# Mamba-2 scan: the sample chunk first on all partitions, the half states passed under the prompt chunks, the mask added on TensorE

## The diff under test

The scan becomes one loop of 23 iterations. Its 20 steps are 4 for the sample chunk, which now comes first, with heads 0 to 15 on partitions 0 to 63 and heads 16 to 31 on partitions 64 to 127, and 8 for each prompt chunk; the outputs of a step come three iterations after its differences. The causal mask is added in PSUM by one matmul of a rounded identity with a mask of 0 and -1e30 at the head of each step, in place of VectorE's minimum, and ScalarE takes the exponential from PSUM. The sample states pass as 16 halves of 512 KB, one an iteration from iteration 3 on: unit R reads a half state as the stationary operand against 8 columns of C (before, C was stationary and the state moved), GpSimd scales it, and the two S units add its sums, one matmul each. The prompt state is summed a group at a time (H), and the transposes, CB and B of the prompt chunks are spread over the iterations (XT, CB, BT) through four PSUM banks in rotation. The decay stage before it lays its small tables out for the two halves and makes the masks.

```diff
-assert MB_ACS % 8 == 0 and MB["EA"] % 8 == 0
+MB_XDW2 = MB_PICK + MH
+MB_MASK = MB_XDW2 + 1024
+assert MB_ACS % 8 == 0 and MB["EA"] % 8 == 0 and MB_MASK % 8 == 0
...
+            v.tensor_copy(eye_r, k.const("ident"))
+            v.tensor_scalar(mask_p, k.const("tril_p"), -NEG, NEG, ALU.mult, ALU.add)
+            v.tensor_scalar(mask_s, k.const("tril_s"), -NEG, NEG, ALU.mult, ALU.add)
...
+SCAN_ITERS = 23
+SCAN_EXTRA = {0: [("XT2", 0), ("XT2", 1), ("BC2", 0)], 1: [("CB", 0), ("BT", 0)], 2: [("XT", 0, 0), ("XT", 0, 1)],
+              3: [("XT", 0, 2)], 4: [("XT", 0, 3)], 7: [("H", 0, 0)], 8: [("H", 0, 1)], 9: [("XT", 1, 0), ("H", 0, 2)],
+              10: [("H", 0, 3), ("CB", 1)], 11: [("XT", 1, 1)], 12: [("BT", 1)], 13: [("XT", 1, 2)], 15: [("XT", 1, 3)],
+              17: [("H", 1, 0)], 19: [("H", 1, 1)], 21: [("H", 1, 2)], 22: [("H", 1, 3)]}
+SCAN_WEIGH = {3: (0, 0), 4: (0, 1), 5: (0, 2), 6: (0, 3), 10: (1, 0), 12: (1, 1), 14: (1, 2), 16: (1, 3)}
+
+
+def scan_units(it):
+
+    units = [("S", it - 4, i) for i in range(2) if 4 <= it < 20]
+    if 3 <= it < 19:
+        units.append(("R", it - 3))
+    return units + SCAN_EXTRA.get(it, [])
...
+            def load(j):
+                sp.dma_start(flat(HB[j % 4]), io["ssm"][j // 2][:, j % 2 * 1024:j % 2 * 1024 + 1024]).then_inc(state_in[j % 4], 16)
+
+            for j in range(4):
+                load(j)
+            for j in range(16):
+                sp.wait_ge(*vec_did.at("unit", ("S", j, 1)))
+                sp.dma_start(io["ssm_sample"][j // 2][:, j % 2 * 1024:j % 2 * 1024 + 1024], flat(HB[j % 4])).then_inc(state_out[j % 4], 16)
+                if 1 <= j < 13:
+                    sp.wait_ge(state_out[(j - 1) % 4], 16 * ((j - 1) // 4 + 1))
+                    load(j + 3)
...
+            def seg(n):
+                c, q = step(n)
+                if n >= 2:
+                    pe.wait_ge(*act_did.at("e", n - 2))
+                out = k.bank(2 + n % 2)
+                if c == 2:
+                    mm(out[:, 0:256], eye_r, mask_s.unsqueeze(1).to_broadcast([P, 4, 64]), start=True, stop=True)
+                    for i in range(4):
+                        for h in range(2):
+                            head = 16 * h + 4 * q + i
+                            ins = mm(out[half[h], 64 * i:64 * i + 64], pick[:, head:head + 1].bitcast(F32).to_broadcast([P, 64]),
+                                     ACS[:, smp].bitcast(F32), start=False, stop=True, skip_group_check=True)
+                else:
+                    mm(out, eye_r, mask_p.unsqueeze(1).to_broadcast([P, 4, P]), start=True, stop=True)
+                    for i in range(4):
+                        head = 4 * q + i
+                        ins = mm(out[:, i * P:i * P + P], pick[:, head:head + 1].to_broadcast([P, P]), ACS[:, tokens(c)],
+                                 start=False, stop=True, skip_group_check=True)
+                ins.then_inc(*pe_did.tick("seg", n))
...
+            def outputs(n):
+                c, q = step(n)
+                if n:
+                    pe.wait_ge(*vec_did.at("y", n - 1 if n <= 4 else n - 2))
+                if c == 2:
+                    pe.wait_ge(*vec_did.at("unit", ("XT2", q // 2)))
+                    pe.wait_ge(*pool_did.at("m", n))
+                    for i in range(4):
+                        for h in range(2):
+                            ins = mm(k.ps[half[i % 2], h, i // 2 * 64:i // 2 * 64 + 64], XDT2[half[h], 4 * q + i, :],
+                                     SEG[n % 4][half[h], 64 * i:64 * i + 64], start=True, stop=True)
+                else:
+                    pe.wait_ge(*vec_did.at("unit", ("XT", c, q // 2)))
+                    if c:
+                        pe.wait_ge(*act_did.at("unit", ("H", 0, q // 2)))
                         for i in range(2):
                             f = 2 * q + i
+                            mm(k.ps[:, n % 2, 256 + i * P:256 + i * P + P], flat(HT)[:, f * P:(f + 1) * P], XBC[:, 20 + q // 2, tokens(c)],
                                start=True, stop=True)
+                    pe.wait_ge(*pool_did.at("m", n))
                     for i in range(4):
+                        ins = mm(k.ps[half[i % 2], n % 2, i // 2 * P:i // 2 * P + P], XDT[:, 4 * q + i, :], SEG[n % 4][:, i * P:i * P + P],
                                  start=True, stop=True)
+                ins.then_inc(*pe_did.tick("y", n))
...
+            def unit(u):
+                n, out = unit_no[u], k.bank(bank_of(u))
+                if n >= 4:
+                    pe.wait_ge(*(act_did if copied(plan[n - 4]) else vec_did).at("unit", plan[n - 4]))
...
+                elif u[0] == "H":
+                    _, c, g = u
+                    pe.wait_ge(*pool_did.at("xdw", c, g))
+                    pe.wait_ge(*act_did.at("unit", ("BT", c)))
+                    ins = mm(out, BT[:, g, :], flat(XDW)[:, 512 * g:512 * g + 512], start=True, stop=True)
+                elif u[0] == "R":
+                    b, h = u[1] // 2, u[1] % 2
+                    pe.wait_ge(state_in[u[1] % 4], 16 * (u[1] // 4 + 1))
+                    for a in range(8):
+                        ins = mm(out[:, TS * a:TS * a + TS], flat(HB[u[1] % 4])[:, a * P:a * P + P],
+                                 XBC[:, 20 + 2 * h + a // 4, TP + TS * b:TP + TS * b + TS], start=True, stop=True)
+                else:
+                    b, h = u[1] // 2, u[1] % 2
+                    rows = slice(64 * h + 32 * (b // 4), 64 * h + 32 * (b // 4) + 32)
+                    pe.wait_ge(*pool_did.at("xdw2"))
+                    pe.wait_ge(*vec_did.at("bm", b % 4))
+                    ins = mm(out, BM[b % 4][rows, u[2], :], flat(XDW2)[rows, 512 * u[2]:512 * u[2] + 512], start=True, stop=True)
+                ins.then_inc(*pe_did.tick("unit", u))
+
+            for it in range(SCAN_ITERS):
+                if it < 20:
+                    seg(it)
+                if it >= 3:
+                    outputs(it - 3)
+                for u in scan_units(it):
+                    unit(u)
...
+                        col = 32 * c + 4 * q + i
+                        ins = s.activation(SEG[it % 4][:, w * i:w * i + w], k.ps[:, 2 + it % 2, w * i:w * i + w], ACT.Exp, bias=TN[:, col:col + 1])
+                    ins.then_inc(*act_did.tick("e", it))
...
+            for it in range(SCAN_ITERS):
+                if it < 20:
+                    c, q = step(it)
+                    pool.wait_ge(*act_did.at("e", it))
+                    if c == 2:
+                        pool.wait_ge(*act_did.at("unit", ("BC2", 0)))
+                        m = SEG[it % 4][:, 0:256].rearrange("p (a b) -> p a b", a=4)
+                        other = bcm(BC2[:, 256 + 64 * (q // 2):320 + 64 * (q // 2)], 4)
+                    else:
+                        pool.wait_ge(*act_did.at("unit", ("CB", c)))
+                        m = SEG[it % 4].rearrange("p (a b) -> p a b", a=4)
+                        other = bcm(CB[c][:, q // 2, :], 4)
+                    g_.tensor_tensor(m, m, other, ALU.mult).then_inc(*pool_did.tick("m", it))
...
+                if 3 <= it < 19:
+                    j = it - 3
+                    pool.wait_ge(*pe_did.at("unit", ("R", j)))
+                    g_.tensor_tensor(HB[j % 4], HB[j % 4], bc(EE[:, 2 + j // 2, 16 * (j % 2):16 * (j % 2) + 16], 64), ALU.mult)\
+                        .then_inc(*pool_did.tick("hb", j))
...
+                elif u[0] == "R":
+                    b, fs = u[1] // 2, slice(8 * (u[1] % 2), 8 * (u[1] % 2) + 8)
+                    here = Y[:, fs, TP + TS * b:TP + TS * b + TS]
+                    vec.wait_ge(*pe_did.at("unit", u))
+                    ins = v.tensor_tensor(here, here, src[:, 0:64].rearrange("p (a t) -> p a t", a=8), ALU.mult)
+                else:
+                    part = flat(HB[u[1] % 4])[:, 512 * u[2]:512 * u[2] + 512]
+                    vec.wait_ge(*pool_did.at("hb", u[1]))
+                    vec.wait_ge(*pe_did.at("unit", u))
+                    ins = v.tensor_tensor(part, part, src, ALU.add)
+                ins.then_inc(*vec_did.tick("unit", u))
...
-            def sums_of(pair, g):
-                u = 4 * pair + g
-                if u >= 3:
-                    pe.wait_ge(*vec_did.at("HB", 2 * ((u - 3) // 4) + 1, (u - 3) % 4))
-                for i in range(2):
-                    r = slice(32 * i, 32 * i + 32)
-                    ins = mm(k.bank(sums[u % 3 * 2 + i]), BM[pair % 2][r, g, :], flat(XDW)[r, 512 * g:512 * (g + 1)],
-                             start=True, stop=True)
-                ins.then_inc(*pe_did.tick("hb", pair, g))
-
-            for pair in range(NB // 2):
-                reads(2 * pair)
-                reads(2 * pair + 1)
-                pe.wait_ge(*vec_did.at("bm", pair))
-                for g in range(4):
-                    sums_of(pair, g)
...
-                    v.tensor_tensor(two(SEG[q % 4][0:n, :, 0:n]),
```

(220 more changed lines are left out.)

109 lines of the change are left out of this document (23 added, 86 removed).

## The computation

```python
# prompt: b = 1, t = 256, chunk = 128, h0 = 0;  sample: b = 8, t = 8, chunk = 8, h0 = state_ssm
# 32 heads of 64 in 4 groups (r = 8 heads each), state of 128 per head
def step(h, inp):
    x_q, dt_q, b_q, c_q = inp
    acum = jnp.cumsum(dt_q * a_gr, axis=1)
    seg = acum[:, :, None] - acum[:, None, :]
    lmat = jnp.exp(jnp.where(causal, seg, -jnp.inf))
    xdt = x_q * dt_q[..., None]
    cb = jnp.einsum('bign,bjgn->bijg', c_q, b_q)
    y = jnp.einsum('bijgr,bjgrp->bigrp', cb[..., None] * lmat, xdt)
    y = y + jnp.einsum('bign,bgrpn->bigrp', c_q, h) * jnp.exp(acum)[..., None]
    to_end = jnp.exp(acum[:, -1:] - acum)
    h = h * jnp.exp(acum[:, -1])[..., None, None] \
        + jnp.einsum('bjgn,bjgrp->bgrpn', b_q, xdt * to_end[..., None])
    return h, y
...
y = y + d_skip.astype(F32)[:, None] * xs.astype(F32)
```

## The kernel as it stood

| what | before |
|---|---|
| median of 3 runs | 2649.55 us (2643.4 to 2651.14) |
| profiled execution, its own time | 2643.5 us |
| its span | 2641.6 us |
| TensorE busy | 2399.9 us, 91% of the span |
| VectorE busy | 1516.9 us, 57% |
| ScalarE busy | 1042.8 us, 39% |
| GpSimd busy | 199.1 us, 8% |
| mean granted TensorE clock | 0.921 |

### Profiler output for the unedited kernel

One profiled execution on the slowest core, in us unless ns is written; L12 is line 12 of the kernel. 1 busy time (PEld: TensorE's weight loads), 2 busy tenths in 40 slices (PEclk: granted clock), 3 DMA queues, 4 the chain that ended last, 5 costly groups with the idle time before them and its releaser, 6 DMA issues. The chain is left out here.

```text
span 2641.6 us, 48594 instructions
## 1 busy us (share of the span) xinstructions
PE 2399.9 (91%) x20945; PEld 2159.0 (82%) x20945; DVE 1516.9 (57%) x2465; ACT 1042.8 (39%) x1823; POOL 199.1 (8%) x218
## 2 busy tenths in 40 slices
PE   5989999998789999899989977599997989989999
PEld 5789779997557888799989953299997678959998
DVE  6765456544256777556444965556546495455643
ACT  3633145433335444345334641234433523324432
POOL 0000210000010000010000135110000000021000
PEclk8999899998879999899999966599998899979999
DMA  4220024444111222034434413333443220013442
GB/s 163 102 91 4 38 96 148 155 145 174 38 40 41 81 81 80 30 131 153 151 116 160 144 69 113 142 128 141 147 151 106 96 96 35 8 65 128 145 159 100
DMA packets 44565, 276.77 MB, mean 105 GB/s; under 512 B 5264, under 2 KB 5296, under 8 KB 14144
## 3 DMA queue, kind: packets, MB, share of 16 engines
q1 hardware_dynamic: 44112, 273.03, 29.2%
q0 software_dynamic: 240, 0.64, 0.1%
HBM read 257.40 MB, written 16.24 MB: 104 GB/s over the span
## 5 line engine op out<-in xcount | busy, mean ns | idle before, releaser
L340 PE MATMUL banks<-rounded,rounded 128*128 128x320 f32 x3184 | 1005.3, 316 | 81.8 <-DVE rounded L805 28.4
L341 PE MATMUL banks<-rounded,rounded 128*128 128x320 f32 x3184 | 996.2, 313 | 0.0
L342 PE MATMUL banks<-rounded,rounded 128*128 128x320 f32 x3184 | 995.9, 313 | 0.0
L330 DVE TENSOR_TENSOR rounded<-weight_ring,rounded 128x1024 fp32r<-128x1024 f32 x398 | 486.3, 1224 | 471.6 <-ACT rounded L323 471.5
L340 PEld LDWEIGHTS banks<-rounded,rounded 128*128 128x128 f32 x3184 | 609.2, 191 | 98.3 <-DVE rounded L805 29.7
L341 PEld LDWEIGHTS banks<-rounded,rounded 128*128 128x128 f32 x3184 | 610.5, 192 | 1.0 <-issue 0.2
L342 PEld LDWEIGHTS banks<-rounded,rounded 128*128 128x128 f32 x3184 | 609.4, 191 | 0.0
L323 ACT ACTIVATE rounded<-weight_ring 128x1024 fp32r<-128x1024 f32 x398 | 419.3, 1057 | 401.7 <-PE banks L342 371.8
L573 ACT ACTIVATE arena<-banks 128x320 f32<-128x320 f32 x128 | 55.9, 437 | 239.9 <-PE banks L342 239.9
L1168 PE MATMUL banks<-arena 64*64 64x64 f32 x4032 | 139.3, 222 | 10.1 <-PEq L769 7.5
L600 DVE TENSOR_TENSOR arena<-arena 128x320 f32<-128x320 f32 x128 | 62.7, 490 | 139.2 <-ACT arena L573 139.1
(11 more groups left out here) (414 smaller groups left out, 2914.9 us busy)
## 6 DMA issues: line engine op xcount, KB each, us to landing
weight_ring<-in_panels SPq DMA_DIRECT2D x207, 1024.0 KB, 4.7
arena<-in_pages SPq DMA_DIRECT2D x64, 320.0 KB, 3.5
arena<-in_ssm SPq DMA_DIRECT2D x8, 1024.0 KB, 7.9
out_ssm_sample<-arena SPq DMA_DIRECT2D x8, 1024.0 KB, 5.3
arena<-in_wkv SPq DMA_DIRECT2D x2, 2048.0 KB, 7.6
out_wkv_sample<-arena SPq DMA_DIRECT2D x4, 1024.0 KB, 3.9
consts<-in_consts SPq DMA_DIRECT2D x1, 1704.5 KB, 9.7
residual<-in_x SPq DMA_DIRECT2D x1, 1280.0 KB, 5.6
```

What stands on the lines that cost most here:

```text
L330: self.k.nc.vector.tensor_tensor(self.k.w_lo[:, i % SPLIT], self.raw(i), self.k.w_hi[:, i % SPLIT].bitcast(F32), ALU.subtract)\
L340: mm(out, hi, x_hi, start=start, stop=False)
L341: mm(out, hi, x_lo, start=False, stop=False)
L342: return mm(out, lo, x_hi, start=False, stop=stop)
```

## Expected

TensorE was to bound the scan: about 100 us at full clock, some 180 at half, about 122 with 60% at full, plus 10 to fill and drain: some 133 us, 10 less than before; kernel 2640 us, between 2605 and 2685.

## Measured

Slower: a run takes 1.4% more time than it did.

| | before | after |
|---|---|---|
| median, same chip | 2646.48 us (4 runs) | 2683.36 us (4 runs, 2670.37 to 2685.72) |
| ratio to before | | 1.0136, 95% interval 1.0112 to 1.0161 |
| span of the profiled execution | 2641.6 us | 2683.9 us |
| TensorE busy | 2399.9 us | 2479.8 us |
| from the scan's first matmul to the first of the next stage | 150.3 us | 186.8 us |

The kernel became 37 us slower, and the changed stage, with the 8 us in which the next one starts, is 36.5 us longer. Of the other 5.8 us of the span's difference 5.1 lie ahead of the Mamba layer, in code that the change does not touch, and about 1 us in the decay stage before the scan.

The account below looks back on a forecast made before the run.

Parts of the forecast that it names:

- the assumption that 60% of TensorE's time would be at full clock: Mamba scan: 60% of TensorE's time at full clock, giving about 122 us before 10 us to fill and drain.
- the way in which it could fail: Mamba scan: narrow matmuls keep the clock at 0.50, stage 190 us, kernel about 2695 us; any slower result had chance 0.34.
- The prediction's own prices at half clock: TensorE in the scan: 58 us for 32 sums, 58 us for state reads, 80 us for chunk work.
- half-clock case: Mamba scan with TensorE's clock kept at 0.50 though never idle: stage 190 us, kernel about 2695 us.
- the reduction for the short matmuls: TensorE in the scan: short matmuls only partly slower at half clock, so some 180 us in all.
- The other engines: Mamba scan: GpSimd and VectorE each need some 60 to 65 us in all, so TensorE becomes the limit.

## Looking back

### Why the prediction was wrong

**The main cause.** The new pipeline is bound by TensorE, and TensorE ran it at half clock. It was busy for 178.6 of 186.8 us at a mean granted clock of 0.58, against 105.3 of 150.3 us at 0.60 before: its work had grown, as forecast, and the clock had not risen with it, as the forecast needed. Of the matmuls that had grown, the sums of the sample states ran on 32 rows, one after the other. With only these sums run over all 128 rows, zeros in the rows that do not belong, the same computation took 2618.86 us instead of 2683.36 (0.9883 and 1.0136 of the kernel before), and TensorE needed 107.9 us for it at a granted clock of 0.94. The stage fell from 186.8 to 116.7 us. So the clock is worth about 65 us, more than the whole loss of 37 us; at the higher clock the new design beats the old one by 1.2% (interval 0.9856 to 0.991).

**The step that failed** was the assumption that 60% of TensorE's time would be at full clock, for which the prediction named no row; by it the stage was to take 133 us, 10 us less than before. The pipeline did keep TensorE busy, as forecast; the clock did not follow. In the changed kernel it stood at 0.96 in 10 us of the sample chunk's steps, nearly all of them before any sum of a half state, and at 0.50 in the 50 us behind the start of the first 32-row sums (at 1564.16 us), with TensorE busy in every one of them. From 1565 to 1715 us it was 0.55, a mix of 10% of the time at 2.4 GHz and 90% at 1.2 (0.1 x 1.00 + 0.9 x 0.50). The kernel before had shown the same: 9.00 of 9 us busy at 0.50, in a stretch filled mostly with sums on 32 rows. It had shown it in the prompt chunks too, where no matmul spans 32 rows (start and end, length, busy time by engine, clock, DMA share, GB/s):

```profile
1555.00:1564.00 9.00, 9.00 (x69) 6.54 (x66) 6.41 (x16) 6.18 (x20) 7.48 (x7) 0.50 0.00 0
```

The prediction put the first of these rows under the way in which it could fail: narrow matmuls that hold the clock at half. It priced that case at 190 us for the stage and 2695 us for the kernel; 186.8, with the 8 us in which the next stage starts, and 2683.36 were measured. The measured time lies just inside the stated 2605 to 2685 us, but that is the width of the range; the forecast was 10 us faster, and the kernel became 37 us slower.

The Trainium skill, "TensorE: Matmul & The Clock Gate", Part 1 (The HAM clock gate), says that a gate on TensorE's clock opens according to how busy the engine has recently been. If busy is read as the share of time in which matmuls run, this trace does not agree: 150.00 of 150 us at 0.55.

**The prices.** For all of TensorE's work the prediction had some 100 us at full clock and some 180 us at half. The first held: 107.9 us at 0.94 were measured with the wide sums. The second was too low. The prediction's own prices at half clock (58 us for the sums, 58 for the reads, 80 for the chunks) add up to 196, and it took off 16 because the short matmuls were to slow down only partly; but 178.6 us were measured at 0.58 already, and by estimate (178.6 x 0.58 / 0.50) it is some 205 us at half clock throughout. So the half-clock case came out near its price partly by luck: too few microseconds for TensorE, and a lower clock than there was. Two unpaired sums cost 3.78 us at half clock and 1.98 at full, nearly as priced (1.80 and 0.95 for each). A read of a half state cost 3.58 and 1.85 us, against 3.65 and 1.9. So the reduction for the short matmuls was the term that was off: those of the reads took nearly double at half clock.

**Growth of work.** Sums and reads rose from 26.5 and 15.0 us to 53.2 and 52.0. That is a second condition of the loss beside the clock: with the sums put side by side on two row groups TensorE was busy for 155.3 us, still at 0.58, and the kernel took 2650.7 us, 0.2% above the kernel before. With the reads cut to one matmul (seven eighths of them left out) it took 2597.27 us: 44 us less for the reads, and the clock, which rose to 0.85.

**The other engines** were as forecast: GpSimd and VectorE are busy for 63.5 and 64.9 us of the stage, and set no end. Waits between the engines as the cause are ruled out by a run in which nothing but the rows of the sums was widened, with every wait where it was (and other sequences' tokens in the sums): it took 2616.99 us.

**What stays open.** Why the clock stays low is not shown, only these points: 32 rows to 128 in the sums raised it from 0.58 to 0.94, and seven eighths of the reads left out raised it from 0.58 to 0.85. Either change alone raised it, so the 32-row sums are not the cause by themselves: with the short reads they ran at 1.00 for 49 us on end. Nor do rows explain the first fall: with the wide sums the clock also fell to 0.50 as the first of them began, but after 4 us it was back, and it stayed at 1.00 for 86 us. Pairing the 32-row sums in the kernel with the short reads lowered the clock from 0.85 to 0.69, but there both falls came in waits of 3.3 and 2.6 us for loads. No rule was worked out from these points.

### What to carry to other kernels

A TensorE without a gap need not be a TensorE at full clock (here 150.00 of 150 us busy, at 0.55): before a pipeline is built to keep it busy, read the granted clock of the stretch where the same kind of matmul already ran without a gap, and price the new pipeline at that level. Where a narrow matmul costs the same time on all rows (here 1.98 us for two sums at full clock, on 32 rows or on 128), try it with zeros in the other rows; here that was worth about 65 us, for 16 multiplications and a copy, some 21 us, on an engine with slack. Count what a rearranged product costs the engine that will be the limit: both the sums and the reads here doubled or more when they were made to fit the pipeline.

### What was not expected of the hardware

- The same 813 matmul records took TensorE 178.59 us or 107.89 us, depending on whether 64 of them span 32 rows or 128. Untouched matmuls between them sped up too: the read of a half state from 3.58 to 1.85 us.
- Less TensorE work made a kernel slower: with the short reads, pairing the sums raised the time from 2597.27 to 2612.05 us as the granted clock of the stage fell from 0.85 to 0.69. New waits of 6.4 us, nearly all for loads, make half of the stage's 12.1 us, and the clock fell in two of them.
- The clock fell from 1.00 to 0.50 as the first sums of a half state began, whether these spanned 32 rows or 128, with TensorE busy before and behind it. With 128 rows it was back at 1.00 after 4 us; with 32 it stayed at 0.50 for 50 us.
